# Streaming encoder step: the layer norm's chunks on VectorE, taken one at a time or in pairs

### Which function is being tuned?

```python
def layer_norm(x, g, b):
    xf = x.astype(jnp.float32)
    mu = jnp.mean(xf, -1, keepdims=True)
    var = jnp.mean(jnp.square(xf - mu), -1, keepdims=True)
    return ((xf - mu) * lax.rsqrt(var + EPS) * g + b).astype(x.dtype)

def trunk_layer(x, ...):
    x = layer_norm(ALPHA * x + 0.5 * swiglu(x, lw['w_ffn1_in'], lw['w_ffn1_out']), g[0], b[0])
    mix, ... = token_mixing(x, ...)
    x = layer_norm(ALPHA * x + mix, g[1], b[1])
    x = layer_norm(ALPHA * x + memory_attend(x, mem_k, mem_v, lw['mem_w_q'], lw['mem_w_o']), g[2], b[2])
    x = layer_norm(ALPHA * x + 0.5 * swiglu(x, lw['w_ffn2_in'], lw['w_ffn2_out']), g[3], b[3])
```

### What does the change do?

VectorE takes chunks 0 and 1 alone, as before, and chunks 2 and 3, 4 and 5, 6 and 7 each in one instruction of 128x544 elements (two chunks of 272 tokens), the mean or 1/sqrt being read twice through a broadcast. The semaphores that it waits on and raises are unchanged but are raised by 2 for a pair. Subtracts still run two groups ahead. `residual_last(1)` comes after the multiply of chunks 2 and 3, and `head(1)` after that of chunks 4 and 5 and the `lo` of 2 and 3. ScalarE, TensorE and GpSimd have the same instructions as before.

```diff
--- before.py
+++ after.py
@@ -100,6 +100,10 @@
 
 
 CO_PAIR = (3, 0, 1, 0, 1, 0, 1, 0)
+
+
+
+NORM_GROUPS = [(0, 1), (1, 1), (2, 2), (4, 2), (6, 2)]
 
 
 def build(nc, io):
@@ -1368,39 +1372,47 @@
                     ve.drain()
                     ve.tensor_scalar(RSTD[:, hs(h)], RSTD[:, hs(h)], 0.0, EPS / ALPHA ** 2, ALU.max, ALU.add).then_inc(S["var"], 1)
 
-                def sub(h, c):
-                    y = Yf[:, ch(c, h)]
-                    tt(y, y, MEAN[:, hs(h)], ALU.subtract)
-
-                def mul(h, c):
-                    y = Yf[:, ch(c, h)]
-                    tt(y, y, RSTD[:, hs(h)], ALU.mult).then_inc(S["ln_d"], 1)
-
-                def lo(h, c):
-                    ve.wait_ge(S["y_fin"], 16 * n + 8 * h + c + 1)
-                    settle(ve)
-                    tt(XL[:, ch(c, h)], Yf[:, ch(c, h)], XH[:, ch(c, h)].bitcast(F32), ALU.subtract).then_inc(S["x_ready"], 1)
+                def feats(buf, h, c, k):
+                    return buf[:, 0:KC * T].rearrange("p (c t) -> p c t", c=KC)[:, c:c + k, hs(h)]
+
+                def all_of(stat, h, k):
+                    return stat[:, hs(h)].unsqueeze(1).to_broadcast([128, k, TH])
+
+
+                def sub(h, c, k):
+                    y = feats(Yf, h, c, k)
+                    tt(y, y, all_of(MEAN, h, k), ALU.subtract)
+
+                def mul(h, c, k):
+                    y = feats(Yf, h, c, k)
+                    tt(y, y, all_of(RSTD, h, k), ALU.mult).then_inc(S["ln_d"], k)
+
+                def lo(h, c, k):
+                    ve.wait_ge(S["y_fin"], 16 * n + 8 * h + c + k)
+                    settle(ve)
+                    tt(feats(XL, h, c, k), feats(Yf, h, c, k), feats(XH, h, c, k).bitcast(F32),
+                       ALU.subtract).then_inc(S["x_ready"], k)
 
                 ve.drain().then_inc(S["stats_ready"], 1)
                 residual_last(0)
                 head(0)
                 for h in (0, 1):
-                    for c in range(2):
-                        sub(h, c)
+                    for g in NORM_GROUPS[:2]:
+                        sub(h, *g)
                     ve.wait_ge(S["rstd"], 2 * n + h + 1)
                     settle(ve)
-                    for c in range(KC):
-                        if c + 2 < KC:
-                            sub(h, c + 2)
+                    for i_, g in enumerate(NORM_GROUPS):
+                        if i_ + 2 < len(NORM_GROUPS):
+                            sub(h, *NORM_GROUPS[i_ + 2])
                         ve.drain()
-                        mul(h, c)
-                        if c:
-                            lo(h, c - 1)
-                        if h == 0 and c == 2:
+                        mul(h, *g)
+                        if i_:
+                            lo(h, *NORM_GROUPS[i_ - 1])
+                        if h == 0 and i_ == 2:
                             residual_last(1)
-                        if h == 0 and c == 5:
+                        if h == 0 and i_ == 3:
                             head(1)
-                    lo(h, KC - 1)
+                    lo(h, *NORM_GROUPS[-1])
 
             ve.memset(XH[:, KC * T:].bitcast(F32), 0.0)
             ve.memset(XL[:, KC * T:].bitcast(F32), 0.0)
```

### Where does the old version spend its time?

How to read it: one execution, slowest core, us unless ns; L and a number is a source line. 1 busy time by engine, 2 the same in 40 slices (tenths; PEclk the granted TensorE clock), 3 DMA queues, 4 the chain that set the end, 5 groups by cost and what they waited for, 6 DMA issues and landing times.

```text
span 3055.5 us, 54729 instructions
## 1 busy us (share of the span) xinstructions
PE 2936.7 (96%) x22374; PEld 2813.5 (92%) x22374; DVE 1069.3 (35%) x1864; ACT 917.1 (30%) x1404; POOL 1087.8 (36%) x454
## 2 busy tenths in 40 slices
PE   7999999899999999999999999999999999999996
PEld 7999998699998799999999999877999988999995
DVE  3111245643435461112331121566434254511123
ACT  2222243322334252222332221533223342422223
POOL 3343323034362234434333434321333622333431
PEclk9999999999999999999999999999999999999998
DMA  3222222022252022222222222211222511222222
GB/s 140 90 83 89 90 76 81 22 78 84 83 194 76 30 82 90 83 88 90 77 87 88 84 90 88 75 64 36 78 83 85 199 56 53 73 89 89 83 90 85
DMA packets 74436, 259.80 MB, mean 85 GB/s; under 512 B 10704, under 2 KB 13648, under 8 KB 72848
## 3 DMA queue, kind: packets, MB, share of 16 engines
q1 hardware_dynamic: 65520, 238.58, 24.1%
q10 hardware_dynamic: 8736, 18.64, 1.7%
HBM read 249.32 MB, written 7.87 MB: 84 GB/s over the span
## 4 chain that ended last, share of the span: by engine, by line
PE 88%; DVE 5%; issue 2%; ACT 2%; DVEq 2%; ACTq 1%
PE PS L320 87%; DVE XL L1320 1%; DVE Y L1320 1%; ACT Y L923 1%; DVEq L1395 0%; DVE PT L1635 0%; DVE SC L1610 0%; ACT LNT L923 0%; ACT WH L923 0%; DVE P L1625 0%; DVE O L1323 0%; DVE LNT L1320 0%; DVE LNT L1323 0%; DVEq L1810 0%; PE PS L590 0%
## 5 line engine op out<-in xcount | busy, mean ns | idle before, releaser
L310 POOL TENSOR_TENSOR WL<-WR,WH 128x1024 fp32r<-128x1024 f32 x450 | 1087.6, 2423 | 1911.4 <-ACT WH L923 1911.0
L320 PE MATMUL PS<-XH,WH 128*128 128x272 f32 x4192 | 927.1, 292 | 49.3 <-DVE XL L1320 40.3
L320 PE MATMUL PS<-XL,WH 128*128 128x272 f32 x4192 | 915.6, 290 | 0.0
L320 PEld LDWEIGHTS PS<-XH,WH 128*128 128x128 f32 x4192 | 679.3, 189 | 68.8 <-DVE XL L1320 52.4
L923 ACT ACTIVATE WH<-WR 128x1024 fp32r<-128x1024 f32 x455 | 479.6, 1056 | 726.7 <-DMA WR<-in_w 708.0
L320 PEld LDWEIGHTS PS<-XL,WH 128*128 128x128 f32 x4192 | 680.1, 190 | 0.0
L320 PE MATMUL PS<-XH,WL 128*128 128x272 f32 x4192 | 651.2, 289 | 0.0
L320 PEld LDWEIGHTS PS<-XH,WL 128*128 128x128 f32 x4192 | 576.7, 189 | 0.0
L1320 DVE TENSOR_TENSOR LNT<-LNT,PS 128x544 f32<-128x544 f32 x88 | 63.4, 721 | 796.1 <-PE PS L320 759.0
L923 ACT ACTIVATE LNT<-PS 128x544 f32<-128x544 f32 x138 | 85.9, 622 | 719.4 <-PE PS L320 719.2
L320 PE MATMUL PS<-HL,WH 128*128 128x272 f32 x1408 | 299.1, 289 | 0.0
(11 more groups left out here) (222 smaller groups left out, 2849.5 us busy)
## 6 DMA issues: line engine op xcount, KB each, us to landing
WR<-in_w SPq DMA_DIRECT2D x455, 512.0 KB, 3.5
Y<-in_x ACTq DMA_DIRECT2D x4, 544.0 KB, 11.8
out_y<-Y ACTq DMA_DIRECT2D x1, 2176.0 KB, 6.6
MRAW<-in_mem ACTq DMA_DIRECT2D x2, 1024.0 KB, 4.8
MKs<-in_memk_in ACTq DMA_DIRECT2D x2, 1024.0 KB, 6.0
MVs<-in_memv_in ACTq DMA_DIRECT2D x2, 1024.0 KB, 9.0
out_mem_k<-MKp ACTq DMA_DIRECT2D x2, 1024.0 KB, 6.0
out_mem_v<-MVp ACTq DMA_DIRECT2D x2, 1024.0 KB, 8.0
```

The lines of the kernel that those rows point to most:

```text
L310: pool.tensor_tensor(WL[s][:, :], WR[s][:, :], WH[s][:, :].bitcast(F32), ALU.subtract).then_inc(lo_ready[s], 1)
L320: return pe.matmul(out, lhsT, rhs, start=start, stop=stop, skip_group_check=True)
```

### What were the times without the change?

| what | value |
|---|---|
| time, median of 3 runs (lowest to highest) | 3059.01 us (3057.55 to 3063.16) |
| the profiled execution: its time, its span | 3057.24 us, 3055.5 us |
| mean granted TensorE clock | 0.989 |
| TensorE (PE) busy | 2936.7 us, 96% |
| VectorE (DVE) busy | 1069.3 us, 35%, 1864 instructions |
| ScalarE (ACT) busy | 917.1 us, 30% |
| GpSimd (POOL) busy | 1087.8 us, 36% |
| chain that ended last | PE 88%, DVE 5%, issue 2%, ACT 2% |

### What was predicted before the run?

TensorE, 96% busy, was taken as the bound, so only its waits at layer norms count: 4 x 3.3 + 3 x 1.8 = 18.6 us lost, about 1 us gained in the last norm, clock plus or minus 5 us; 3076 us, range 3062 to 3090.

### What happened to the run time?

New time over old: 1.0096, so slower.

The changed kernel takes 3089.86 us (median of 6 runs, 3085.36 to 3092.84) against 3061.16 us for the kernel before beside it (6 runs): 28.7 us more, a ratio of 1.0096 with a 95% interval of 1.0085 to 1.0107. The profiled execution took 3089.82 us, its span 3088.0 us, and its mean granted TensorE clock was 0.983.

The account below looks back on a forecast made before the run.

Parts of the forecast that it names:

- a chunk waits for its partner: Layer norms: nothing of a pair is released until both chunks are done, so the kernel gets slower, chance 0.83.
- chunk 2 of the first half start about 2.0 us later: First half of a layer norm: chunk 2 waits for chunk 3's two ScalarE passes as well, about 2.0 us later.
- the gap of 1.62 us: TensorE, first half: with chunk 4 now after the second half's statistics, its one gap becomes two of over 2 us.
- the slow clock as a term of plus or minus 5 us around nothing: TensorE after a gap: slow-clock stretches may come oftener or more seldom, plus or minus 5 us on the total.
- 1 us for the last: Last layer norm, with no product behind it: gains about 1 us.
- 3.3 us for each norm after a projection and 1.8 us after an FFN: Second half: chunk 2 starts this much later than before; four norms at 3.3 us and three at 1.8 us.
- the pair's multiply held by GpSimd: Second half: the pair's multiply starts inside GpSimd's 2.67 us weight pass, part of chunk 2's 3.3 us delay after a projection.
- The side not taken: All seven norms: VectorE's cycle falls below TensorE's 1.13 us a chunk, 1 us waits go, 3051 us; faster had chance 0.08.

### Why the prediction had the side right and the size too small

**The main cause.** VectorE makes XL, the last operand that TensorE needs, only when ScalarE has finished both chunks of a pair, and so TensorE gets the first chunk of each pair late. Undoing that alone ("XL alone" below: each chunk's XL with its own wait, subtract and multiply still two chunks wide) took the kernel from 28.7 us above the kernel before to 1.6 us above it (3060.4 against 3058.8 us). Keeping that wait with narrow XL instructions and single releases left it 29.1 us above (3088.1 us); pairing XL and nothing else gave 26.9 us (3086.0 us). The saving on VectorE was real (1047.4 us busy after, 1069.3 us before) but of no use, as VectorE sat idle ahead of most XL pairs (1.08 us in the first half of the second layer norm) and TensorE is the engine that sets the end.

**Most of its price hangs on where the statistics stand.** In the changed kernel VectorE makes the second half's statistics ahead of XL of chunks 4 and 5. With all pairs kept and the statistics moved behind the XL of chunks 4 and 5, the kernel took 3067.0 us, 8.2 us above before: 20.5 of the 28.7 us came back, since the products of chunks 4 and 5 then fill the gap. A kernel with the early statistics and every instruction one chunk wide took 3058.7 us, within 0.1% of before. So the early statistics alone cost nothing, the late pairs with late statistics 8.2 us, and both together 28.7 us.

**Right: slower, because a chunk waits for its partner.** The forecast was 3076 us with a range of 3062 to 3090 us; measured were 3089.86 us, at the range's very end. The forecast had chunk 2 of the first half start about 2.0 us later, since ScalarE's two passes over chunk 3 come first. Counted from VectorE's first subtract (950.81 before, 954.95 after), it started 2.3 us later (957.91 before, 964.31 after), and TensorE idled 1.92 us ahead of it. The forecast also had chunk 4 come behind the statistics, and the gap of 1.62 us that TensorE had in the first half become two of over 2 us: they are 1.92 and 2.61 us.

**Wrong: the slow clock as a term of plus or minus 5 us around nothing.** This is the largest error. The forecast's sum was 18.6 us for the seven norms, less 1 us for the last: 17.6 us. The two profiled executions differ by 32.5 us. Of the 15 us that are missing, 9.7 are the rate of the matmuls: the change of the spacing between matmuls that start within 0.55 us of each other, summed over both traces, which is mostly the clock. The forecast had it at zero. TensorE was granted half the clock (1.2 for 2.4 GHz) in 19 stretches, 78.5 us together, ahead of the last norm, against 8 stretches and 37.5 us before. Over all timed runs the mean granted clock was 0.984 against 0.989 of the kernel before. The length of such stretches alone doesn't give the price: the kernel with the early statistics and single chunks had 14 of them, 54.6 us, and its rate was 1.8 us better than before. One stretch began right behind a wait of 1.92 us. The chain that ended last shows it in one row (start us, us, matmuls): the 18 of chunks 2 and 3 and the first 4 of the sums.

```profile
964.31 4.98 PE PS L324 x22
```

The windows of TensorE at this place after: stretch, its length, busy us (matmuls), granted clock; the last two columns are of DMA.

```profile
964.00:966.00 2.00, 1.69 (x8) 0.63 0.00 0
966.00:968.00 2.00, 2.00 (x11) 0.51 0.00 0
968.00:970.00 2.00, 2.00 (x11) 1.00 0.00 0
```

With XL alone the same 22 matmuls took 3.50 us, their wait between chunks 2 and 3 included, at full clock:

```profile
957.90 3.50 PE PS L324 x22
```

So 1.5 us went right in front of the statistics, for which VectorE then waited 5.18 us. With XL alone a slow stretch came too, but only from 965.7 on, behind the statistics, and the norm as a whole lost nothing. The Trainium skill, "TensorE: Matmul & The Clock Gate", section "A second HAM failure mode: psum-queue depth-cycling", describes a kernel whose short idle times between groups of matmuls make the clock go back and forth. This trace agrees in that the short waits and the slow stretches grew together (19 stretches for 8); no run here changes one without the other.

**Too small: 3.3 us for each norm after a projection and 1.8 us after an FFN.** By the starts of the same matmuls in both traces, waits in the seven norms added up to 22.5 us where the forecast had 18.6: 14.6 us in the four after a projection (forecast 13.2) and 7.9 us in the three after an FFN (forecast 5.4). With the clock the norms after a projection lost 5.9, 4.9, 5.8 and 3.3 us. The step that was too small is the second half's. Its chunk 2 was to start 3.3 us later than before; in the second norm it started 5.1 us later (976.06 before, 985.33 after, with the norm itself 4.14 us later). TensorE waited twice there, 0.77 us for chunk 1 and then 1.29 us for the pair, whose XL began at 984.55. The rest of the missing 15 us are 3.0 us of waits outside the norms, and against that the last norm gained 2.6 us where 1 was forecast.

**Seen, but not a cause of the difference: the pair's multiply held by GpSimd.** The subtract and multiply at 978.67 took 3.56 us, while GpSimd's weight pass ran from 979.20 for 2.45 us. TensorE waited 0.77 us for the XL behind them, and 1.08 us for the same chunk before the change, where GpSimd held the XL itself. The kernel with XL alone has the same two at 3.57 us and loses nothing in that norm, as TensorE didn't wait at all in its second half. The Trainium skill, "SBUF — State Buffer", section "SBUF: two separate sides", says that a VectorE instruction with two SBUF inputs and a GpSimd instruction that reads SBUF exclude each other for their whole length. The trace agrees: in the last norm, where GpSimd has nothing to do, the same two took 1.52 us.

**The side not taken** (VectorE's shorter cycle lets it keep ahead of TensorE, 3051 us) failed at ScalarE: VectorE waited 46.1 us for ScalarE ahead of its XL in the whole profile, 35.1 us before the change, and 33.2 us with XL alone. The totals of these waits, after and then with XL alone (us in total, times, longest us):

```profile
DVE XL L1324 <- ACT Y L927: 46.1, 45, 1.7
```

```profile
DVE XL L1324 <- ACT Y L927: 33.2, 61, 0.9
```

**Open.** No run isolates the clock, as nothing here sets it. The same subtraction of starts, made for the other kernels' profiled executions, gives a rate of 12.2 us (the wait for both chunks with narrow XL), 8.8 us (only XL in pairs), 8.0 us (pairs in the second half only), 1.9 us (later statistics) and -1.8 us for each of the two kernels that release XL alone. So the cost of the clock came back wherever the loss did, and went where the loss went; that speaks for the waits as its source, in one execution each. Why a stretch starts at one wait and not at another, and why 8.2 us of the difference lie outside the layer norms (5.2 of them rate), isn't settled.

### What carries over to other kernels?

Widening an instruction saves only its own engine's time, but its wait and its release become those of the last part: ask what the part that was ready first was feeding. Subtract and multiply in pairs cost next to nothing here (1.6 us by the medians, with a ratio of 1.0016 and an interval of 1.0003 to 1.0028), while XL in pairs cost 27 us, as TensorE, 96% busy, was next. And take the parts of a change one by one: moving the statistics recovered 20.5 of 28.7 us, undoing XL's pairs 27.1 of them, and these two add up to more than the whole. Where two parts of a change act jointly, each repair looks like the cause until the other is tested alone.

### What did the runs show of the hardware that was not expected?

The clock didn't follow the length of the last wait. After 1.92 us of idle TensorE went to the lower clock within chunk 2 in the changed kernel (0.63 granted from 964 to 966, 0.51 from 966 to 968). After 1.94 us of idle at the same place it kept the higher one in the kernel with the later statistics, where the next slow stretch came 16 us later, behind waits of 0.62 and 1.29 us. A longer instruction and a blocked one are also easy to confuse: a 544-column VectorE instruction takes 0.72 us free, and a subtract and a multiply of that width 1.52 us together free and 3.56 us beside GpSimd.
